# Four neighbouring weight rows in each partition for the experts of a two-layer encoder

**Profile.** How to read it: one execution, slowest core, us unless ns; L and a number is a source line. 1 busy time by engine, 2 the same in 40 slices (tenths; PEclk the granted TensorE clock), 3 DMA queues, 4 the chain that set the end, 5 groups by cost and what they waited for, 6 DMA issues and landing times. The chain is left out here.

```text
span 2059.5 us, 24207 instructions
## 1 busy us (share of the span) xinstructions
PE 1931.8 (94%) x9130; PEld 1259.0 (61%) x9130; DVE 1412.7 (69%) x1509; ACT 1071.8 (52%) x959; POOL 462.0 (22%) x196
## 2 busy tenths in 40 slices
PE   5999999989699999999994999999699999999998
PEld 3777755567366666666663777676556666666664
DVE  4736336543898989898983553464588889898986
ACT  3350223321576767677753122351266767676764
POOL 1000000000043424242412220000014344434440
PEclk9999986888899999999997999899799999999999
DMA  5212220015699999999974112242569999999993
GB/s 178 82 48 76 85 82 14 1 42 182 232 370 384 385 383 385 384 383 384 387 260 150 60 63 82 84 159 99 207 255 373 391 377 391 379 391 376 387 384 132
DMA packets 151811, 487.37 MB, mean 237 GB/s; under 512 B 17060, under 2 KB 25764, under 8 KB 151752
## 3 DMA queue, kind: packets, MB, share of 16 engines
q1 hardware_dynamic: 137168, 452.13, 58.0%
q0 software_dynamic: 7168, 17.32, 3.8%
q10 hardware_dynamic: 7416, 17.12, 2.4%
HBM read 467.56 MB, written 17.30 MB: 235 GB/s over the span
## 5 line engine op out<-in xcount | busy, mean ns | idle before, releaser
L660 DVE TENSOR_TENSOR ring_r<-ring,arena_r 128x4096 fp32r<-128x4096 f32 x190 | 832.6, 4422 | 0.2
L578 PE MATMUL bank<-arena_r 128*66 128x512 f32 x3072 | 755.6, 393 | 0.9 <-DVE arena_r L687 0.9
L655 ACT ACTIVATE arena_r<-ring 128x4096 fp32r<-128x4096 f32 x192 | 692.8, 3626 | 33.3 <-PE bank L578 21.7
L578 PEld LDWEIGHTS bank<-arena_r 128*66 128x66 f32 x3072 | 416.8, 137 | 283.2 <-DVE arena_r L687 1.2
L578 PE MATMUL bank<-ring_r,arena_r 128*66 128x512 f32 x1536 | 396.9, 394 | 0.0
L578 PEld LDWEIGHTS bank<-ring_r,arena_r 128*66 128x66 f32 x1536 | 205.1, 137 | 131.9 <-DVE ring_r L660 0.4
L159 PE MATMUL bank<-ring_r 128*128 128x512 f32 x896 | 216.9, 394 | 0.0
L159 PEld LDWEIGHTS bank<-ring_r 128*128 128x128 f32 x896 | 166.1, 188 | 35.4
L777 POOL DMA_INDIRECT arena<-h_normed,small x32 | 123.8, 3870 | 28.7 <-POOL small L774 28.7
L789 POOL DMA_INDIRECT out_h<-arena,small x16 | 53.9, 3371 | 321.7 <-ACT arena L711 321.7
L159 PE MATMUL bank<-ring_r,arena_r 128*128 128x512 f32 (+1 forms) x488 | 118.8, 401 | 7.1 <-DVE small_r L966 4.7
(11 more groups left out here) (279 smaller groups left out, 1694.3 us busy)
## 6 DMA issues: line engine op xcount, KB each, us to landing
ring<-in_expert_w_gate SPq DMA_DIRECT2D x64, 2048.0 KB, 11.3
ring<-in_expert_w_up SPq DMA_DIRECT2D x64, 2048.0 KB, 11.6
ring<-in_expert_w_down SPq DMA_DIRECT2D x64, 2048.0 KB, 10.5
ring<-in_even_w_in SPq DMA_DIRECT2D x8, 2048.0 KB, 9.2
ring<-in_odd_w_in SPq DMA_DIRECT2D x6, 2048.0 KB, 8.8
uT<-in_rpb_tiles SPq DMA_DIRECT2D x14, 512.0 KB, 3.7
ring<-in_even_w_out SPq DMA_DIRECT2D x2, 2048.0 KB, 8.3
arena<-h_mid ACTq DMA_DIRECT2D x8, 512.0 KB, 5.1
```

The lines of the kernel that those rows point to most:

```text
L578: ins = pe.matmul(bank[banks[half]][0:CAP, :], high(lhs[a_](4 * rows + k)), high(w(k)), start=(rows == 0 and (a_, b_, k) == (0, 0, 0)), st ...
L655: act.activation(high(self.wh[self.HIGH_OF[j]]), ring[:, s], ACT.Copy).then_inc(self.w_hi, 1)
L660: dve.tensor_tensor(high(ring[:, s]), ring[:, s], part(self.wh[self.HIGH_OF[j]]), ALU.subtract).then_inc(self.w_lo, 1)
```

**Starting point.**

- median of 3 runs: 2062.6 us (2060.75 to 2077.03)
- the profiled execution's own time: 2061.29 us
- its span: 2059.5 us
- TensorE matmul (PE) busy: 1931.8 us, 94%
- VectorE (DVE) busy: 1412.7 us, 69%
- ScalarE (ACT) busy: 1071.8 us, 52%
- DMA packets; mean rate: 151811; 237 GB/s
- mean granted TensorE clock: 0.949

**Reference program.**

```python
def expert_choice_ffn(u, w_router, w_gate, w_up, w_down):
    ...
    gate, idx = lax.top_k(jnp.swapaxes(aff, 1, 2), cap)      # cap = 2 * 528 // 16 = 66
    xs = u[bidx, idx]
    hdn = jax.nn.silu(jnp.einsum('becd,edf->becf', xs, w_gate)) * jnp.einsum('becd,edf->becf', xs, w_up)
    ys = jnp.einsum('becf,efd->becd', hdn, w_down) * gate[..., None].astype(u.dtype)
    return jnp.zeros_like(u).at[bidx, idx].add(ys)
```

**Patch.** A unit is again 512 neighbouring rows of an expert's weights, but partition p now holds rows 4p to 4p + 3 instead of rows p, 128 + p, 256 + p and 384 + p. These four rows are one run of 16 KB in memory. To match, the transposes of the tokens and of the hidden activations take every fourth column of a block of 512, starting at k, instead of 128 neighbouring ones, and the experts use two additional gain tables in the same order, which are read at the start. The number and size of the other instructions stay.

```diff
--- before.py
+++ after.py
@@ -77,7 +77,7 @@
             rounded = {n: first.enter_context(nc.sbuf_tensor(n + "_r", shape, F32R)) for n, shape in SPACES[1:]}
         ring, small, uT, arena = (sb(n, shape) for n, shape in SPACES)
         ident = sb("ident", [128, 128])
-        gcol = sb("gcol", [128, 6, KB])
+        gcol = sb("gcol", [128, 8, KB])
         bank = [ctx.enter_context(nc.psum_tensor(f"bank{i}", [128, 512], F32)) for i in range(8)]
 
         minus_half = small[:, 1599:1600]
@@ -205,9 +205,9 @@
             with sp.Fori(0, NE) as e:
                 for j in range(MOE_UNITS):
                     s = moe_slots[layer][j]
-                    w = a[names[j]][layer].rearrange("e (k p) c -> e p k c", p=128)
+                    w = a[names[j]][layer].rearrange("e (r p k) c -> e r p k c", r=2, p=128)
                     sp.wait_ge(ring_used[s], e + moe_base[layer][1][s])
-                    sp.dma_start(full_rows(ring[:, s]), w[bass.ds(e, 1), :, 4 * rows[j]:4 * rows[j] + 4, :]
+                    sp.dma_start(full_rows(ring[:, s]), w[bass.ds(e, 1), rows[j], :, :, :]
                                  .rearrange("e p k c -> p (e k) c")).then_inc(ring_in[s], 16)
 
         token_meta = sm(920, KB * NM, k=KB)
@@ -552,8 +552,8 @@
                 pe.wait_ge(self.gathered, self.nth(e, 16, 16))
                 self.freed(pe, self.xT_in, e, 2, half)
                 for k in range(4):
-                    c = 128 * (4 * half + k)
-                    ins = pe.transpose(bank[7][:, k * CAP:(k + 1) * CAP], self.xs[:, c:c + 128], ident[0:CAP, 0:CAP])
+                    xs = self.xs[:, half * BLK:half * BLK + BLK].rearrange("r (p k) -> r k p", k=4)[:, k]
+                    ins = pe.transpose(bank[7][:, k * CAP:(k + 1) * CAP], xs, ident[0:CAP, 0:CAP])
                 ins.then_inc(self.xs_turned, 1)
 
             def nth(self, e, per_expert, i):
@@ -594,7 +594,7 @@
                     self.freed(pe, self.h_lo, e, 2, half)
                     for k in range(4):
                         ins = pe.transpose(bank[6][:, k * CAP:(k + 1) * CAP],
-                                           self.hid[:, half * BLK + 128 * k:half * BLK + 128 * k + 128],
+                                           self.hid[:, half * BLK:half * BLK + BLK].rearrange("r (p k) -> r k p", k=4)[:, k],
                                            ident[0:CAP, 0:CAP])
                     ins.then_inc(self.h_turned, 1)
 
@@ -731,7 +731,7 @@
             def xT_copy(self, dve, e, halves_=range(2)):
                 for half in halves_:
                     dve.wait_ge(self.xs_turned, self.nth(e, 2, half + 1))
-                    g = gcol[:, self.gain, 4 * half:4 * half + 4]
+                    g = gcol[:, 6 + self.l, 4 * half:4 * half + 4]
                     dve.tensor_tensor(self.xT[:, 4 * half:4 * half + 4],
                                       bank[7][:, 0:4 * CAP].rearrange("p (k c) -> p k c", k=4),
                                       g.unsqueeze(2).broadcast_to([128, 4, CAP]), ALU.mult).then_inc(self.xT_in, 1)
@@ -2133,6 +2133,9 @@
 
             for i, n, l in ((1, "ffn_norm_g", 0), (2, "attn_norm_g", 1), (3, "ffn_norm_g", 1)):
                 eng.dma_start(gcol[:, i], gain_columns(n, l), allow_slow_non_contiguous=True).then_inc(consts_in, 16)
+            for i in range(2):
+                eng.dma_start(gcol[:, 6 + i].rearrange("p (h k) -> p h k", h=2),
+                              a["ffn_norm_g"][i].rearrange("(h p k) -> p h k", h=2, k=4)).then_inc(consts_in, 16)
             for i, n in enumerate(("even_m_norm_g", "even_r_norm_g")):
                 eng.dma_start(gcol[:, 4, 4 * i:4 * i + 4], a[n].rearrange("(k p) -> p k", p=128),
                               allow_slow_non_contiguous=True).then_inc(consts_in, 16)
@@ -2192,7 +2195,7 @@
                 fenced(act)
                 n_in.act(act, step)
                 if layer == 0:
-                    act.wait_ge(consts_in, 16 * 9)
+                    act.wait_ge(consts_in, 16 * 11)
                 fenced(act)
                 if layer == 0:
                     even_in.act(act, step, gates)
```

**Predicted.** The prediction took TensorE to bound the kernel where the change acts, with the weights behind it. Free transposes and weights plus 0.5 us for two constants gave 2062.6 + 0.5 = 2063 us, range 2050 to 2082.

**After the run.** Run time went up by 2.6%.

| | before | after |
|---|---|---|
| median | 2061.8 us (4 runs) | 2120.9 us (4 runs, 2114.5 to 2123.0) |
| the profiled execution's own time | 2061.3 us | 2121.4 us |
| its span | 2059.5 us | 2119.6 us |
| PE busy | 1931.8 us, 94% | 1972.7 us, 93% |
| DVE, ACT busy | 1412.7, 1071.8 us | 1414.0, 1068.9 us |

The ratio of the runs is 1.026, with a 95% interval of 1.0235 to 1.0292: the kernel is 2.6% slower (the two medians are 59.1 us apart). The pieces did grow (half the packets), and VectorE and ScalarE do the same work.

What follows compares the result with a forecast made beforehand.

Steps and rivals of the forecast that it cites:

- TensorE bounds the kernel: Experts: TensorE works without a gap, 34.15 us per expert, 1093 us for both layers, over half of the time.
- the weights come behind it: Weight-fetching queue: it waited 318.0 us of 400 us for TensorE to hand back a slot, so transfers follow TensorE.
- Unless the strided reading is slower, this costs nothing: Sixteen transposes an expert, columns four apart: no added time, four still holding TensorE 0.22 us.
- The rival of the prediction: Strided stationary reads take four times as long: 0.165 us more per transpose, 84 us, 2147 us; slower had chance 0.14.
- If that makes them land sooner, the queue only waits longer for a slot; nothing of it lies on the path: Expert weight transfers: same bytes in a quarter of the pieces, with no time gained on the path.
- Two more constants at the start: Issued ahead of the mixer's first weights: about 0.49 us each, 1.0 us, perhaps half reaching the end.

Runs made afterwards that it cites:

- the first comparison: Four runs of the changed kernel against the kernel before: 2120.9 us beside 2061.8, ratio 1.026.
- two of four of the second: The changed kernel itself run once more against the kernel before: 2111.8, 2122.9, 2112.1 and 2121.1 us, ratio 1.0240.

**Why the prediction was wrong.**

The prediction was 2063 us, within 1% of before, and the kernel took 2120.9 us, 2.6% longer by the ratio of the runs. The main cause lies in the experts. It has two parts of about the same size: transposes with a column step of four, which hold TensorE 0.39 us per group of four and not 0.22, and a gather of the next expert's tokens (an indirect DMA issued by GpSimd) that now lands after TensorE wants it. With the strided transposes alone the kernel took 2085.3 us beside 2062.8, and each expert 34.91 us in place of 34.15, 24 us in all. The rest of the loss in the experts, 22 to 28 us in the two profiles of the changed kernel, is the gather (13.9 and 18.1 us of it are idle time of the matmul side in the experts' loops). With the gather issued ahead of the scatter, the indirect DMA that adds the last expert's rows to the residual, and everything else of the change left in, each expert took 34.91 us again and the waits were gone.

- "TensorE bounds the kernel" and "the weights come behind it": right. The queue that fetches them waited 347 us of 400 for TensorE after the change, 318 before. With the large pieces, contiguous transposes and an early gather the ratio was 0.9989 (0.9965 to 1.0012): with the gather out of the way, larger pieces neither cost nor gain.
- Of the sixteen transposes an expert, "Unless the strided reading is slower, this costs nothing": the step that failed first. It is slower; a load of 66 x 128 went from 143 to 218 ns, and four transposes from 0.22 to 0.39 us. The rival of the prediction had the mechanism and a factor of four, 84 us; measured is a factor of 1.8 in the time that four of them hold TensorE, 0.17 us x 128 groups = 22 us, and 24 us by the length of the experts. The Trainium skill (SBUF — State Buffer, "Door 1: The DMA port swizzle") says that on-chip memory is read at full rate only with two or more hits in each line of 16 bytes. A step of four floats gives one hit in each, and the trace agrees that it costs, with the 218 ns above. The same note has "4 fp32" as how far one can stride for free; for a step of four that does not hold here.
- "If that makes them land sooner, the queue only waits longer for a slot; nothing of it lies on the path": right for the weights, and blind for what shares the DMA engines with them: the second step that failed. The gather's landing went from 11.5 to 13.8 us after its issue, and to 14.3 with the large pieces alone, while it stayed at 11.5 with the strided transposes alone. The Trainium skill (DMA: Bandwidth & Descriptors, "Queues, rings and completion order") has each engine take turns between queues packet by packet; the trace agrees in that the packets that it counts fell from 151811 to 78629 for the same bytes while the gather in the other queue slowed. That the turns are the reason is not shown.
- The prediction looked at no slack but that of the weights. In the experts' loops TensorE had no idle time before, but one supplier stood near to making it wait. In layer 0 a gather was issued at 989.07 us, landed 11.5 us later, and was wanted at 1006.24, a slack of 5.7 us. The change took 2.3 us by the slower landing and 3.8 us of the lead, from 17.2 to 13.4 us: the scatter's instruction on GpSimd, ahead of the gather, took 5.6 us in place of 1.5, and TensorE itself came 0.3 us later. Together that is more than the slack.
- In layer 1 the slack was smaller already before the change: 7 of its 16 scatters took 5.8 us, and the rows were then wanted 12.9 us behind the gather's issue. There the slower landing is enough. With the large pieces alone, the experts of layer 1 waited and those of layer 0 didn't, 2079.0 us in all (ratio 1.0083).
- The scatter's 4.1 us are a matter of when it starts against a 4.4 us VectorE subtraction. Started up to 0.03 us behind the start of the subtraction it took 1.5 us. Started 0.034 us or more behind it, it lasted until 1.5 us after the next VectorE subtraction began: 5.8 us at 0.034 to 0.06 us, 5.6 at 0.19, and with the gather issued early 5.0 at 0.82 and 4.5 at 1.24. The strided transposes bring the later start, and so do contiguous ones that take as long: with three of four issued twice the experts took as long as in the changed kernel. The Trainium skill (SBUF — State Buffer, "Who interferes with whom") says that a VectorE instruction with two inputs in on-chip memory contends with a GpSimd instruction that reads there, and that the order in which they are issued decides which of them is blocked. The trace agrees, with the durations above: where the scatter was short, it was the subtraction beside it that took longer, 4.47 us and not 4.42.
- A wait can also cost clock, but seldom did. One wait of 1.20 us for a gather was followed by a granted clock of 0.50, the lower of TensorE's two levels (1.2 GHz), from 639.1 to 642.5 us, and that expert took 37.88 us. It is the only one of the 22 waits in the loops of that profile; with the large pieces alone the granted clock stayed at 1.00 through 14 waits of up to 1.73 us.
- Two more constants at the start, 1.0 us, of which perhaps half was to reach the end: no loss shows. The first transpose of the experts stood at 535.4 us before and at 537.2 and 535.4 us in the two profiles after.
- Of the 59 us, some 10 are neither. In three of four runs of the first comparison and two of four of the second, the mean granted clock was 0.941 to 0.944, and the time 2120 to 2123 us; at 0.947 to 0.949 it was 2112 to 2114. The first profile shows such a run, with 11.7 us more in the mixer between the experts, where the granted clock was 0.50 for some 30 us behind a wait of 4.6 us. The kernel before has such runs too, 2075.1 at 0.942 beside 2061.1 at 0.950. So the experts' loss, 47 and 52 us in the two profiles, is what the change costs. What sets the length of such a stretch stays open: a wait of 4.15 us was followed by only 10 us of it. So does whether the change lengthens the wait, which was 4.6 and 4.15 us in the changed kernel, 2.6 before, and 2.2 to 3.2 in the other variants.

**What to carry to other kernels.**

A bounding engine without idle time says nothing of how near its suppliers are. For each of them, small ones above all, take the time from issue to landing and the time until it is wanted, and price the change against that difference. Larger pieces in one DMA queue made another queue's small transfer land later here, and work in front of a transfer on its issuing engine delays it as much as a slower transfer does; a transfer that waits for nothing should be issued ahead of one that does.
A change of layout moves cost to whatever reads the new layout: look at the width and step of those reads, even where they are 6% of an engine's instructions, as the 512 transposes are of TensorE's 9130.

**What the runs showed of the hardware.**

- Loading 66 x 128 float32 values as the stationary side took 218 ns with a column step of four and 143 ns with neighbouring columns, and a group of four such transposes held TensorE 0.39 and 0.22 us.
- The instruction of an indirect DMA on GpSimd took 1.5 us when it started within 0.03 us of a 4.4 us VectorE subtraction of two operands in on-chip memory, and the subtraction then took 4.47 us in place of 4.42. Started 0.034 us or more behind it, it ended 1.5 us after the next subtraction began, so that it took 5.8 us at the least delay and 4.5 us at 1.24 us. A gather of the same kind took 4.3 us among these subtractions and 1.0 to 1.2 us where it was issued ahead of them.
- A gather of 66 rows, with 4.3 us for its instruction, landed 11.5 us after its issue beside weight traffic in pieces of 4 KB, and 13.8 to 14.3 us beside the same traffic in pieces of 16 KB.
- A late gather kept itself late: with the large pieces alone, the first wait of layer 1 was followed by a wait in each of the 13 experts behind it, and every scatter between them was a long one. Without waits, in the kernel before, long and short scatters alternated there from the third on.
